# Turning the hidden block by VectorE and a round trip through DRAM instead of by TensorE, in a decoder trunk on one core

## The chip, the cores and the metric

The kernel runs on one core of one Trainium2 chip. A core has five engines with their own instruction streams (TensorE or PE for matmuls, VectorE or DVE, ScalarE or ACT, GpSimd or POOL, SyncE or SP, which here only issues DMAs), an on-chip memory SBUF of 128 partitions, a smaller accumulator memory PSUM of eight banks, and 16 DMA engines, which serve the DMAs that SP, POOL and ACT issue. The metric is the time of one execution on the device in microseconds, less being better.

## The reference

Two decoder layers on 256 tokens of width 2048, all float32. In each layer a mixer (sliding-window attention with sinks in the first, forgetting attention in the second) and a SwiGLU feed-forward network follow each other, each between two RMSNorms. The change touches only the feed-forward network:

```
def swiglu_ffn(h, w_gate_up, w_down):
    gu = h @ w_gate_up
    gate, up = gu[..., :D_FF], gu[..., D_FF:]
    return (jax.nn.silu(gate) * up) @ w_down
...
x = x + rmsnorm(swiglu_ffn(rmsnorm(x, g[2]), ...), g[3])
```

D_FF is 5632.

## The kernel before, in words

**Precision.** Each float32 matrix is split in two parts, a rounded one (`_hi`, made by ScalarE) and the remainder (`_lo`, made by VectorE by subtraction). A product is three matmuls: hi by hi, hi by lo, lo by hi (`product`, lines 1667 to 1669). All three matmuls of a product have the moving part 128x512.

**Units and steps.** The work is a row of units of 32 steps each. A step is one product of a 128x128 piece of the activations (x turned, in `a_hi`, `a_lo`) with a weight tile of 128x512. In the feed-forward part a group g of 512 hidden columns takes two units: the gate unit (part 0) and the up unit (part 1), 11 groups in a layer. Gate and up sums for the two token halves t = 0, 1 collect in PSUM banks `main[0]`, `main[1]` and `main[2]`, `main[3]`. ScalarE takes silu of the gate (line 964), VectorE multiplies by the up sum into `h_sb` (`multiply_gate`, line 1380), the first half near the end of the up unit (step 29), the second at step 1 of the next unit.

**The down product of a group in pairs.** For groups 0 to 9 the product of the hidden block with the down weights is done during the next group's two units by seven products of sums in place of eight (a Winograd scheme). The hidden block, turned (hidden index on the partitions), is cut in four quarters a11, a12, a21, a22; four sums of them (`s_sb`) are made by VectorE (`sum_hidden`) and split into `s_hi` and `s_lo`. Sums of the weights are made by DMAs that add into `down_w` (`sum_weights`, line 1594), which POOL issues; T1, T2, T3, T4 are such sums, B11, B21, B22 plain weights. The tables near line 70 say at which step of a gate unit or up unit each piece of this work stands: `PRODUCT_STEPS` (18 for the first product of a gate unit, 20, 22 and so on), `PAIR_HI` for splits of the weights, `ADD_STEPS` for adding a product to `y_sb`. Nothing of them changes but the three tables of the diff. Each engine walks through all units and steps in this written order and waits on semaphores only.

**How the hidden block is turned.** In steps 1 and 3 of the next gate unit TensorE turns it: four 128x128 transposes for each token half (`hidden_transposes`, line 1777) into `main[2]` and `main[3]`, which are free until the up unit. ScalarE splits from PSUM at steps 5 and 7 (`hidden_heads`, lines 819 and 820; a copy of one quarter goes to `h_first` in SBUF, from which the sums read it), VectorE takes the remainder (`hidden_rests`, line 1057) and the four sums (lines 1067 to 1072). TensorE waits for `s_made` before it writes the up sums into the same banks.

**The ring and the loads.** Split weights stand in a ring of 24 places (`ring_hi`, `ring_lo`); ScalarE waits for a place until TensorE has used it. SP loads raw weights to `stage`, 512 KB a DMA (line 757), and three blocks of `down_w` in each unit of the pair scheme (line 738). POOL's stream in the feed-forward part is the row of weight sums. The last group of each layer is turned in another way, which stays.

Of the kernel before, what the change touches and what calls it, by code (L numbers as in the profile page):

```python
# [302 lines left out]
def build(nc, x, positions, norm_gains, swa_w_in, swa_sinks, swa_w_out,  # L303
          fox_w_in, fox_b_f, fox_w_out, ffn_w_gate_up, ffn_w_down, out):
    with ExitStack() as ctx:
# [119 lines left out]
        h_turned, h_copied = sem("h_turned"), sem("h_copied")  # L425
# [17 lines left out]

# [67 lines left out]
        def tok(t):  # L511
            return slice(t * P, (t + 1) * P)
# [267 lines left out]
        def _(act):  # L780
# [28 lines left out]
            def hidden_heads(u, i, t):  # L809
# [109 lines left out]
            def unit(u, i):  # L919
                ffn = ffn_part(u)  # L920
                for s in range(STEPS):
# [33 lines left out]
                    if ffn:  # L955
# [10 lines left out]
                        if pair_unit(u) and part == 0 and s in HIDDEN_SPLIT:  # L966
                            hidden_heads(u, i, HIDDEN_SPLIT[s])
# [64 lines left out]
        def _(dve):  # L1032
# [20 lines left out]
            def hidden_rests(u, i, t):  # L1053

                layer, g, _ = ffn_part(u)
                dve.wait_ge(ht_hi, hidden_split(layer, g - 1, t) + 4 * i)
                nc.vector.tensor_tensor(h_lo[:, :, tok(t)], main[2 + t][:, :].rearrange("p (k m) -> p k m", k=4),
                                        h_hi[:, :, tok(t)].bitcast(F32), ALU.subtract).then_inc(ht_lo, 1)

            def sum_hidden(u, i):  # L1060

                made = 2 * pair_number(u) + 8 * i
                a11, a12, a21, a22 = (main[2 + t][:, 2 * k * P:2 * (k + 1) * P] for t in range(NT) for k in range(2))
                a21 = h_first[:, :]
                dve.wait_ge(h_copied, pair_number(u) // 2 + 1 + 2 * i)
# [890 lines left out]
```

## Time and profile before

| | |
|---|---|
| median of 3 runs (lowest, highest) | 2145.27 us (2140.26, 2147.39) |
| the profiled execution, its time | 2145.27 us |
| the profiled execution, its span | 2143.5 us |
| busy in the span: PE, DVE, ACT, POOL | 2073.6, 1672.8, 1258.2, 349.8 us |
| granted TensorE clock, mean | 0.992 |
| moved by DMA | 496.56 MB, 232 GB/s |
| feed-forward transfers: stage, down_w by POOL, down_w by SP | 352, 160 and 120 DMAs of 512 KB |

The span is the time from the first to the last recorded instruction. A busy time is the sum of an engine's instructions, overlaps counted once; idle time behind a releaser is what a group of instructions stood waiting for. Matmuls are pipelined: each shows 0.39 us, but the next starts 0.23 us after it, so starts are what to measure by.

### The profile page before, as it was taken

How to read it: one execution, taken by the hardware profiler on the slowest of the kernel's cores; microseconds unless marked ns; L12 is line 12 of the kernel's file. 1: busy time of each engine (PE TensorE's matmuls, PEld its weight loads, DVE VectorE, ACT ScalarE, POOL GpSimd, SP SyncE). 2: the span in 40 equal slices, each digit the busy share in tenths (PEclk: the TensorE clock that was granted, in tenths of full speed). 3: DMA queues.
4: the chain of work that ended last, by engine and by line, in shares of the span. 5: the costliest groups of instructions: out<-in, count | busy, mean ns of one | idle time of the engine just before them, and what ended most of it. 6: DMA issues, size and time to landing. Idle time of an engine off the chain costs nothing.

```text
span 2143.5 us, 31342 instructions
## 1 busy us (share of the span) xinstructions
PE 2073.6 (97%) x9523; PEld 1691.6 (79%) x9523; DVE 1672.8 (78%) x2859; ACT 1258.2 (59%) x2081; POOL 349.8 (16%) x475
## 2 busy tenths in 40 slices
PE   9999999999999999998999999999999999999996
PEld 7877877787777877776888887887877777877785
DVE  6798667787777877877888887667787777877875
ACT  7765665565565555655666555665565565655552
POOL 2110011111111111110152332011111111111110
PEclk9999999999999999999999999999999999999998
DMA  7699879889988898966687787679889988899873
GB/s 258 214 256 249 220 243 253 240 218 259 252 218 247 227 247 248 239 171 221 201 243 228 211 253 214 220 243 253 237 219 259 248 224 242 219 258 260 221 194 138
DMA packets 255312, 496.56 MB, mean 232 GB/s; under 512 B 17792, under 2 KB 27424, under 8 KB 253680
## 3 DMA queue, kind: packets, MB, share of 16 engines
q1 hardware_dynamic: 203648, 381.47, 55.3%
q0 software_dynamic: 51280, 113.59, 27.6%
q8 instruction: 47, 0.77, 0.1%
q14 instruction: 49, 0.40, 0.1%
q10 hardware_dynamic: 288, 0.33, 0.1%
HBM read 476.41 MB, written 18.91 MB: 231 GB/s over the span
## 4 chain that ended last, share of the span: by engine, by line
PE 74%; DMA 11%; DVE 6%; ACT 4%; issue 4%; ACTq 0%; POOL 0%; SPq 0%; DVEq 0%; POOLq 0%
PE bank L1667 24%; PE bank L1669 23%; PE bank L1668 23%; DMA down_w<-ffn_w_down 9%; DVE ring_lo L1050 3%; ACT ring_hi L795 2%; DMA stage<-ffn_w_down 1%; PE bank L1714 1%; ACT ring_hi L807 1%; PE bank L1739 1%; DVE ring_lo L1042 1%; PE bank L1777 1%; ACT h_sb L964 1%; DVE y_sb L1103 1%; PE bank L1680 1%
## 5 line engine op out<-in xcount | busy, mean ns | idle before, releaser
L1667 PE MATMUL bank<-ring_hi,a_hi 128*128 128x512 f32 x2240 | 883.4, 394 | 1.4 <-DVE ring_lo L1042 1.4
L1669 PE MATMUL bank<-ring_hi,a_lo 128*128 128x512 f32 x2240 | 873.9, 390 | 0.0
L1668 PE MATMUL bank<-ring_lo,a_hi 128*128 128x512 f32 x2240 | 873.7, 390 | 0.0
L1042 DVE SCALAR_TENSOR_TENSOR ring_lo<-stage,g_t,ring_hi 128x512 fp32r<-128x512 f32 x992 | 717.9, 756 | 83.0 <-ACT ring_hi L795 82.0
L795 ACT ACTIVATE ring_hi<-stage,g_t 128x512 fp32r<-128x512 f32 x992 | 665.7, 713 | 152.4 <-DMA stage<-ffn_w_gate_up 63.3
L807 ACT ACTIVATE ring_hi<-down_w 128x1024 fp32r<-128x1024 f32 x280 | 295.8, 1057 | 366.9 <-PE bank L1669 202.7
L1667 PEld LDWEIGHTS bank<-ring_hi,a_hi 128*128 128x128 f32 x2240 | 421.7, 188 | 94.4 <-issue 5.9
L1669 PEld LDWEIGHTS bank<-ring_hi,a_lo 128*128 128x128 f32 x2240 | 421.5, 188 | 89.0
L1668 PEld LDWEIGHTS bank<-ring_lo,a_hi 128*128 128x128 f32 x2240 | 421.9, 188 | 84.8
L1050 DVE TENSOR_TENSOR ring_lo<-down_w,ring_hi 128x1024 fp32r<-128x1024 f32 x280 | 341.2, 1219 | 128.2 <-ACT ring_hi L807 128.0
L1594 POOL DMA_DIRECT2D down_w<-ffn_w_down x160 | 191.9, 1200 | 1146.2 <-DVE ring_lo L1050 1146.2
L1103 DVE TENSOR_TENSOR y_sb<-bank,y_sb 128x512 f32<-128x512 f32 x188 | 129.3, 688 | 107.5 <-PE bank L1669 107.1
L1667 PE MATMUL bank<-ring_hi,s_hi 128*128 128x512 f32 x320 | 127.1, 397 | 35.3 <-DVE ring_lo L1050 32.9
L793 ACT ACTIVATE ring_hi<-stage 128x512 fp32r<-128x512 f32 x160 | 94.2, 623 | 93.7 <-DMA stage<-swa_w_out 33.6
L1040 DVE TENSOR_TENSOR ring_lo<-stage,ring_hi 128x512 fp32r<-128x512 f32 x160 | 104.1, 685 | 54.9 <-ACT ring_hi L793 54.6
L1669 PE MATMUL bank<-ring_hi,s_lo 128*128 128x512 f32 x320 | 125.1, 391 | 0.0
L1668 PE MATMUL bank<-ring_lo,s_hi 128*128 128x512 f32 x320 | 125.1, 391 | 0.0
L1667 PE MATMUL bank<-ring_hi,h_hi 128*128 128x512 f32 x304 | 121.7, 400 | 0.0
L1669 PE MATMUL bank<-ring_hi,h_lo 128*128 128x512 f32 x304 | 119.7, 394 | 0.0
L1668 PE MATMUL bank<-ring_lo,h_hi 128*128 128x512 f32 x304 | 119.7, 394 | 0.0
L1667 PEld LDWEIGHTS bank<-ring_hi,s_hi 128*128 128x128 f32 x320 | 60.1, 188 | 56.4 <-DVE ring_lo L1050 41.3
L884 ACT ACTIVATE prob<-prob,neg_mx 128x129 f32<-128x129 f32 (+3 forms) x128 | 56.9, 446 | 38.0 <-DVE neg_mx L1220 37.8
(171 smaller groups left out, 1401.6 us busy)
## 6 DMA issues: line engine op xcount, KB each, us to landing
stage<-ffn_w_gate_up SPq DMA_DIRECT2D x352, 512.0 KB, 5.0
down_w<-ffn_w_down POOLq DMA_DIRECT2D x160, 512.0 KB, 7.6
down_w<-ffn_w_down SPq DMA_DIRECT2D x120, 512.0 KB, 8.4
stage<-fox_w_in SPq DMA_DIRECT2D x96, 512.0 KB, 4.7
stage<-swa_w_in SPq DMA_DIRECT2D x48, 512.0 KB, 4.8
stage<-swa_w_out SPq DMA_DIRECT2D x64, 256.0 KB, 5.9
stage<-fox_w_out SPq DMA_DIRECT2D x32, 512.0 KB, 5.7
stage<-ffn_w_down SPq DMA_DIRECT2D x16, 512.0 KB, 6.3
```

The lines of the kernel that those rows point to most:

```text
L793: nc.scalar.activation(ring_hi[:, PLACE[u, j], :], src, ACT.Identity).then_inc(hi_ready, 1)
L795: nc.scalar.activation(ring_hi[:, PLACE[u, j], :], src, ACT.Identity, scale=g_t[:, row * KT + j:row * KT + j + 1]).then_inc(hi_ready, 1)
L807: nc.scalar.activation(ring_hi[:, PLACE["pair", p]:PLACE["pair", p] + 2, :], down_w[q % 2][BUFFER[k]][:, :, :], ACT.Identity).then_inc(pai ...
L884: last = nc.scalar.activation(prob[:, b, cols], prob[:, b, cols], ACT.Exp, bias=neg_mx[:, j, t:t + 1], accum_out=den[:, j, t:t + 1])
L1040: nc.vector.tensor_tensor(lo, src, hi, ALU.subtract).then_inc(lo_ready, 1)
L1042: nc.vector.scalar_tensor_tensor(out=lo, in0=src, scalar=g_t[:, row * KT + j:row * KT + j + 1], in1=hi, op0=ALU.mult, op1=ALU.subtract).th ...
L1050: nc.vector.tensor_tensor(ring_lo[:, both, :], down_w[pair_number(u) % 2][BUFFER[k]][:, :, :], ring_hi[:, both, :].bitcast(F32), ALU.subtr ...
L1103: nc.vector.tensor_tensor(dst, ps[:, :], dst, ALU.add).then_inc(pair_added, 1)
L1594: pool.dma_start(to[:, :, :], w.rearrange("(k p) n -> p k n", p=P), accum_op=ALU.add).then_inc(sum_made[k], 16)
L1667: nc.tensor.matmul(dst, hi_a, hi_w, start=start, stop=False, skip_group_check=goes_on)
L1668: nc.tensor.matmul(dst, hi_a, lo_w, start=False, stop=False, skip_group_check=goes_on)
L1669: return nc.tensor.matmul(dst, lo_a, hi_w, start=False, stop=stop, skip_group_check=goes_on)
```

## The change

The transposes of groups 0 to 9 leave TensorE. VectorE transposes 32x32 blocks of `h_sb` within each group of 32 partitions (`turn_group`, steps 0 and 2 of the gate unit) into the new buffer `h_blocks`. POOL writes `h_blocks` to DRAM (512 KB), waits until it has landed, and reads it back with four DMAs of 128 KB in which the 32-row blocks change places (`carry_hidden`); what arrives in `h_t` is the turned block in SBUF. ScalarE splits both halves in one instruction of 1024 columns at step 14, VectorE takes the remainder and the sums at step 15, and the splits of the sums stand at steps 17 and 19 instead of 10 and 12. `h_first`, its copy, and TensorE's wait for `s_made` go.

```diff
-S_HI_STEPS = {10: 0, 12: 1}
-TURNED_STEPS = {1: 0, 3: 1}
-HIDDEN_SPLIT = {5: 0, 7: 1}
+HIDDEN_SPLIT = 14
+S_HI_STEPS = {17: 0, 19: 1}
+TURNED_STEPS = (0, 2)
...
         def hidden_split(layer, g, t):
-            return layer * 2 * FG + 2 * g + t + 1
+            return layer * (GW + 2) + g + 1 + (t if g == GW else 0)
...
+        def hidden_in(to):
+            return to[:, :, :].rearrange("p k m -> p (k m)").rearrange("p (a n i) -> p n a i", a=4, i=Q)
...
-            def hidden_heads(u, i, t):
+            def hidden_heads(u, i):
                 q = pair_number(u)
                 layer, g, _ = ffn_part(u)
-                act.wait_ge(h_turned, q + t + 1 + 4 * i)
+                act.wait_ge(h_loaded, 32 * q + 64 + 128 * i)
                 if q > 0:
                     act.wait_ge(pair_done, NPROD * q + 4 * NPROD * i)
-                if t == 1:
-                    if q > 0:
-                        act.wait_ge(s_made, 2 * q + 8 * i)
-                    nc.scalar.activation(h_first[:, :], main[3][:, 0:2 * P], ACT.Identity).then_inc(h_copied, 1)
-                nc.scalar.activation(h_hi[:, :, tok(t)], main[2 + t][:, :].rearrange("p (k m) -> p k m", k=4), ACT.Identity).then_inc(ht_hi, 1)
+                nc.scalar.activation(h_hi[:, :, :].rearrange("p k (t a i) -> p (k t) a i", t=NT, i=Q), hidden_in(h_t), ACT.Identity).then_inc(ht_hi, 1)
...
-            def hidden_rests(u, i, t):
+            def turn_group(u, i, t):
                 layer, g, _ = ffn_part(u)
-                dve.wait_ge(ht_hi, hidden_split(layer, g - 1, t) + 4 * i)
-                nc.vector.tensor_tensor(h_lo[:, :, tok(t)], main[2 + t][:, :].rearrange("p (k m) -> p k m", k=4),
-                                        h_hi[:, :, tok(t)].bitcast(F32), ALU.subtract).then_inc(ht_lo, 1)
+                q = pair_number(u)
+                dve.wait_ge(hidden, 2 * (layer * FG + g - 1) + t + 1 + 4 * i)
+                if q > 0:
+                    dve.wait_ge(h_stored, 8 * q + 32 * i)
+                to = h_blocks[:, :].rearrange("p (b k t i) -> p b k t i", b=4, k=4, t=NT)[:, :, :, t, :]
+                nc.vector.transpose(to, h_sb[:, t, :].rearrange("p (k b j) -> p b k j", b=4, j=Q)).then_inc(h_turned, 1)
+
+            def hidden_rests(u, i):
+                layer, g, _ = ffn_part(u)
+                dve.wait_ge(ht_hi, hidden_split(layer, g - 1, 0) + 2 * i)
+                split = [to[:, :, :].rearrange("p k (t a i) -> p (k t) a i", t=NT, i=Q) for to in (h_lo, h_hi)]
+                nc.vector.tensor_tensor(split[0], hidden_in(h_t), split[1].bitcast(F32), ALU.subtract).then_inc(ht_lo, 1)
...
+            def carry_hidden(f):
+                pool.wait_ge(h_turned, 2 * f + 2)
+                if f > 0:
+                    pool.wait_ge(h_loaded, 64 * f)
+                pool.dma_start(h_dram, h_blocks[:, :]).then_inc(h_stored, 16)
+                pool.wait_ge(h_stored, 16 * (f + 1))
+                if f > 0:
+                    pool.wait_ge(s_made, 4 * f)
+                    pool.wait_ge(ht_lo, f + 2 * (f // GW))
+                blocks = h_dram.rearrange("(a j) (b r) -> b j a r", j=Q, b=P // Q)
+                to = h_t[:, :, :].rearrange("p k m -> p (k m)").rearrange("p (a r) -> p a r", a=P // Q)
+                for b in range(P // Q):
+                    pool.dma_start(to[Q * b:Q * (b + 1)], blocks[b]).then_inc(h_loaded, 16)
...
                         for g in range(GW):
+                            carry_hidden(GW * layer + g)
                             q = NP_LAYER * layer + 2 * g
...
                 if k == 0 and half == 0:
-                    pe.wait_ge(ht_lo, hidden_split(layer, g - 1, 1) + 4 * i)
+                    pe.wait_ge(ht_lo, hidden_split(layer, g - 1, 0) + 2 * i)
...
                             pe.wait_ge((gate_read, hidden)[part], 2 * (f - 1) + t + 1 + 4 * i)
-                            if part == 1:
-                                pe.wait_ge(s_made, 4 * (layer * GW + g) + 8 * i)
...
-                        if pair_unit(u) and ffn[2] == 0 and s in TURNED_STEPS:
-                            t = TURNED_STEPS[s]
-                            hidden_transposes(ffn[0] * FG + ffn[1] - 1, i, t, main[2 + t], h_turned)
```

`sum_hidden` reads its four quarters from `h_t` instead of the PSUM banks and `h_first`; its four operations keep their size.

Order on POOL in the feed-forward loop, before. The names `down_w0` to `down_w4` are the buffers of the weight sums; a group has the eight sums between one `down_w0` pair (T2 and T4 of the gate unit) and the next.

```order
L1594 DMA down_w0_71<-ffn_w_down 128x2x512 [waits pair_lo] x2
L1594 DMA down_w3_74<-ffn_w_down 128x2x512 [waits pair_lo]
L1594 DMA down_w4_75<-ffn_w_down 128x2x512 [waits pair_lo]
L1594 DMA down_w3_74<-ffn_w_down 128x2x512 [waits pair_lo] x2
L1594 DMA down_w0_71<-ffn_w_down 128x2x512 [waits pair_lo]
L1594 DMA down_w1_72<-ffn_w_down 128x2x512 [waits pair_lo]
```

The same group in the changed kernel, with the carry at its head:

```order
L1611 DMA h_scratch<-h_blocks_67 128x1024 [waits h_loaded,h_turned]
L1619 DMA h_t_65<-h_scratch 32x4x256 [waits ht_lo,s_made,h_stored]
L1619 DMA h_t_65<-h_scratch 32x4x256 x3
L1604 DMA down_w0_71<-ffn_w_down 128x2x512 [waits pair_lo] x2
L1604 DMA down_w3_74<-ffn_w_down 128x2x512 [waits pair_lo]
L1604 DMA down_w4_75<-ffn_w_down 128x2x512 [waits pair_lo]
```

Five DMAs and a wait for the first of them now stand ahead of the sum for T2.

Order on VectorE from the multiply of the second half (`bank3` is the up sum of the second token half) to the remainders of the hidden block, before:

```order
L1380 SCALAR_TENSOR_TENSOR h_sb_64<-bank3,pre_r,h_sb_64 128x512 [waits tile_used,gate_read]
L1036 REGISTER_ALU
L1042 SCALAR_TENSOR_TENSOR ring_lo<-stage,g_t,ring_hi 128x512 [waits hi_ready]
L1036 REGISTER_ALU
L1042 SCALAR_TENSOR_TENSOR ring_lo<-stage,g_t,ring_hi 128x512 [waits hi_ready]
L1103 TENSOR_TENSOR y_sb_60<-bank5,y_sb_60 128x512 [waits pair_added,pair_done]
L1057 TENSOR_TENSOR h_lo_63<-bank2,h_hi_62 128x4x128 [waits ht_hi]
L1048 REGISTER_ALU
L1050 TENSOR_TENSOR ring_lo<-down_w0_71,ring_hi 128x1024 [waits pair_hi]
L1057 TENSOR_TENSOR h_lo_63<-bank3,h_hi_62 128x4x128 [waits ht_hi]
```

And in the changed kernel, from the transpose of the first half:

```order
L1061 STREAM_TRANSPOSE h_blocks_67<-h_sb_64 128x16x32 [waits h_stored]
L1036 REGISTER_ALU
L1042 SCALAR_TENSOR_TENSOR ring_lo<-stage,g_t,ring_hi 128x512 [waits hi_ready]
L1388 REGISTER_ALU
L1390 SCALAR_TENSOR_TENSOR h_sb_64<-bank3,pre_r,h_sb_64 128x512 [waits tile_used,gate_read]
L1061 STREAM_TRANSPOSE h_blocks_67<-h_sb_64 128x16x32 [waits h_stored,hidden]
L1036 REGISTER_ALU
L1042 SCALAR_TENSOR_TENSOR ring_lo<-stage,g_t,ring_hi 128x512 [waits hi_ready]
```

A transpose stands on either side of the second multiply, and the remainder of the hidden block (now `h_lo` from `h_t`, 128x1024) stands further down, behind one weight tile of the next unit.

## Rows read from the trace of the kernel before

**Rows 1.** The page, parts 1, 4 and 5.
```profile
PE 2073.6 (97%) x9523; PEld 1691.6 (79%) x9523; DVE 1672.8 (78%) x2859; ACT 1258.2 (59%) x2081; POOL 349.8 (16%) x475
...
PE 74%; DMA 11%; DVE 6%; ACT 4%; issue 4%; ACTq 0%; POOL 0%; SPq 0%; DVEq 0%; POOLq 0%
...
L1667 PE MATMUL bank<-ring_hi,s_hi 128*128 128x512 f32 x320 | 127.1, 397 | 35.3 <-DVE ring_lo L1050 32.9
```

**Rows 2.** Timeline of TensorE: start us, us, line, operation, tiles; [idle before <-releaser].
```profile
758.23 0.50 PE L1667 MATMUL bank<-ring_hi,s_hi 128*128 128x512 f32 x1 [1.59 <-DVE ring_lo L1050]
...
773.12 0.39 PE L1669 MATMUL bank<-ring_hi,a_lo 128*128 128x512 f32 x1
...
774.49 0.40 PE L1667 MATMUL bank<-ring_hi,a_hi 128*128 128x512 f32 x1
...
787.21 0.39 PE L1667 MATMUL bank<-ring_hi,h_hi 128*128 128x512 f32 x1
...
795.37 0.39 PE L1667 MATMUL bank<-ring_hi,s_hi 128*128 128x512 f32 x1
...
823.80 0.50 PE L1667 MATMUL bank<-ring_hi,s_hi 128*128 128x512 f32 x1 [1.75 <-DVE ring_lo L1050]
```

**Rows 3.** Windows: length; busy of PE, PEld, DVE, ACT, POOL; PEclk, DMA share, GB/s.
```profile
300.00:953.00 653.00, 634.77 (x2819) 521.85 (x2817) 508.59 (x687) 375.46 (x523) 95.20 (x79) 1.00 0.89 240
780.00:782.00 2.00, 2.00 (x11) 1.65 (x10) 1.97 (x6) 0.36 (x1) 1.20 (x1) 1.00 1.05 391
788.00:790.00 2.00, 2.00 (x11) 1.65 (x10) 1.23 (x2) 1.23 (x2) 0.00 (x0) 1.00 0.22 84
976.00:977.00 1.00, 0.00 (x0) 0.00 (x0) 0.00 (x0) 0.00 (x0) 0.00 (x0) 1.00 0.97 354
978.00:979.00 1.00, 0.00 (x0) 0.00 (x0) 0.00 (x0) 0.30 (x1) 0.00 (x0) 0.50 1.04 432
```

**Rows 4.** Timeline of VectorE (DVE), columns as in rows 2.
```profile
773.46 0.74 DVE L1380 SCALAR_TENSOR_TENSOR h_sb<-bank,pre_r,h_sb 128x512 f32<-128x512 f32 x1
...
778.79 1.23 DVE L1050 TENSOR_TENSOR ring_lo<-down_w,ring_hi 128x1024 fp32r<-128x1024 f32 x1 [0.26 <-ACT ring_hi L807]
```

**Rows 5.** Groups by line: forms xcount | busy us, mean ns | idle before.
```profile
L1050 DVE TENSOR_TENSOR ring_lo<-down_w,ring_hi 128x1024 fp32r<-128x1024 f32 x280 | 341.2, 1219 | 128.2 <-ACT ring_hi L807 128.0
...
L807 ACT ACTIVATE ring_hi<-down_w 128x1024 fp32r<-128x1024 f32 x280 | 295.8, 1057 | 366.9 <-PE bank L1669 202.7 <-DMA down_w<-ffn_w_down 164.2
...
L1554 POOL DMA_DIRECT2D p_f<-p_scratch x64 | 35.3, 558 | 21.8 <-PE bank L1739 11.2 <-DMA p_scratch<-p_blocks 8.4 <-issue 2.2
...
L1777 PE MATMUL bank<-ident,h_sb 128*128 128x128 f32 x168 | 26.4, 281 | 24.0 <-DVE h_sb L1380 24.0
...
L1194 DVE STREAM_TRANSPOSE p_blocks<-prob 128x512 f32<-128x512 f32 x16 | 10.7, 669 | 0.0
```

**Rows 6.** Timeline of POOL, columns as in rows 2.
```profile
771.55 1.20 POOL L1594 DMA_DIRECT2D down_w<-ffn_w_down  x1 [7.68 <-DVE ring_lo L1050]
...
780.31 1.20 POOL L1594 DMA_DIRECT2D down_w<-ffn_w_down  x1 [7.56 <-DVE ring_lo L1050]
```

**Rows 7.** DMA issues: whole span (two), 779 to 782, 796 to 799; last, us to landing.
```profile
p_scratch<-p_blocks POOLq DMA_DIRECT2D x16, 384.0 KB, 3.8
p_f<-p_scratch POOLq DMA_DIRECT2D x64, 96.0 KB, 5.7
...
down_w<-ffn_w_down POOLq DMA_DIRECT2D x1, 512.0 KB, 8.3
...
down_w<-ffn_w_down POOLq DMA_DIRECT2D x1, 512.0 KB, 5.8
```

**Rows 8.** All transfers to and from p_scratch.
```profile
DMA to landing us min/median/max: 2.6/5.2/8.9
```

**Rows 9.** Timeline of TensorE at the end of the first layer.
```profile
984.47 1.11 PE L1777 MATMUL bank<-ident,h_sb 128*128 128x128 f32 x4 [10.37 <-DVE h_sb L1380]
...
987.94 0.44 PE L1667 MATMUL bank<-ring_hi,h_hi 128*128 128x512 f32 x1
```

More of the change, by code:

```diff
@@ L369, in build @@
         diag = at("diag", 40 * KB, [P, P])
+        h_blocks = at("h_blocks", 40 * KB, [P, 4 * NT * P])
         s_hi = at("s_hi", 44 * KB, [P, 4, 2, P], F32R)
@@ L372, in build @@
         s_sb = at("s_sb", 8 * KB, [P, 4, 2, P])
-        h_first = at("h_first", 40 * KB, [P, 2 * P])
         x_base = x_sb.manual_sbuf_range[0] if x_sb.manual_sbuf_range else nc.lookup_mloc(x_sb).addr
@@ L442, in build @@
         x_dram = nc.dram_tensor("x_scratch", (SEQ, D), F32, kind="Internal").ap().rearrange("(t p) n -> p t n", p=P)
+        h_dram = nc.dram_tensor("h_scratch", (P, 4 * NT * P), F32, kind="Internal").ap()
         cum_dram = nc.dram_tensor("cum_scratch", (NH, SEQ), F32, kind="Internal").ap()
@@ L965, in unit @@
                                                  scale=pre_r[:, t:t + 1]).then_inc(gate_read, 1)
-                        if pair_unit(u) and part == 0 and s in HIDDEN_SPLIT:
-                            hidden_heads(u, i, HIDDEN_SPLIT[s])
+                        if pair_unit(u) and part == 0 and s == HIDDEN_SPLIT:
+                            hidden_heads(u, i)
                         if pair_unit(u) and part == 0 and s in S_HI_STEPS:
@@ L1051, in rest_pair @@
                                         ring_hi[:, both, :].bitcast(F32), ALU.subtract).then_inc(pair_lo, 1)
-            def hidden_rests(u, i, t):
+            def turn_group(u, i, t):
                 layer, g, _ = ffn_part(u)
-                dve.wait_ge(ht_hi, hidden_split(layer, g - 1, t) + 4 * i)
-                nc.vector.tensor_tensor(h_lo[:, :, tok(t)], main[2 + t][:, :].rearrange("p (k m) -> p k m", k=4),
-                                        h_hi[:, :, tok(t)].bitcast(F32), ALU.subtract).then_inc(ht_lo, 1)
+                q = pair_number(u)
[9 more added lines that the diff above has]
+                nc.vector.tensor_tensor(split[0], hidden_in(h_t), split[1].bitcast(F32), ALU.subtract).then_inc(ht_lo, 1)
             def sum_hidden(u, i):
                 made = 2 * pair_number(u) + 8 * i
-                a11, a12, a21, a22 = (main[2 + t][:, 2 * k * P:2 * (k + 1) * P] for t in range(NT) for k in range(2))
-                a21 = h_first[:, :]
-                dve.wait_ge(h_copied, pair_number(u) // 2 + 1 + 2 * i)
-                s_to = [s_sb[:, n].rearrange("p k m -> p (k m)") for n in range(4)]
+                whole = h_t[:, :, :].rearrange("p k m -> p (k m)").rearrange("p (a k t i) -> p k t a i", a=4, k=4, t=NT)
+                a11, a12, a21, a22 = (whole[:, 2 * k:2 * k + 2, t] for t in range(NT) for k in range(2))
+                s_to = [s_sb[:, n].rearrange("p k (a i) -> p k a i", i=Q) for n in range(4)]
                 nc.vector.tensor_tensor(s_to[0], a21, a22, ALU.subtract).then_inc(s_made, 1)
@@ L1356, in unit @@
                         if pair_unit(u) and part == 0:
-                            if s - 1 in HIDDEN_SPLIT:
-                                hidden_rests(u, i, HIDDEN_SPLIT[s - 1])
-                            if s - 2 in HIDDEN_SPLIT and HIDDEN_SPLIT[s - 2] == 1:
+                            if s in TURNED_STEPS:
+                                turn_group(u, i, TURNED_STEPS.index(s))
+                            if s == HIDDEN_SPLIT + 1:
+                                hidden_rests(u, i)
                                 sum_hidden(u, i)
@@ L1772, in down_pair, with hidden_transposes @@
                 last.then_inc(pair_done, 1)
-            def hidden_transposes(f, i, t, to, signal):
-                pe.wait_ge(hidden, 2 * f + t + 1 + 4 * i)
+            def hidden_transposes(f, t):
+                pe.wait_ge(hidden, 2 * f + t + 1)
                 for k in range(4):
-                    last = nc.tensor.transpose(to[:, k * P:(k + 1) * P], h_sb[:, t, k * P:(k + 1) * P], ident[:, :])
-                last.then_inc(signal, 1)
+                    last = nc.tensor.transpose(xt_ps[t][:, k * P:(k + 1) * P], h_sb[:, t, k * P:(k + 1) * P], ident[:, :])
+                last.then_inc(ht_last, 1)
             def forget_gate():
```

4 lines of the change are left out of this document (2 added, 2 removed).

## The prediction

> **What bounds the kernel now.** I read the busy table and the chain first, then the costliest groups, then one period of the feed-forward loop in the timelines, then the DMA answers. TensorE is busy 97% of the span and carries 74% of the chain that ended last; DMA carries 11% of it [rows 1]. So a microsecond of TensorE work in the feed-forward loop is worth nearly a microsecond, as long as nothing else becomes late. TensorE has one regular wait per feed-forward group: the 320 matmuls with s_hi stand idle 35.3 us in total for a down_w remainder of VectorE [rows 1], some 1.7 us for each of 20 groups. One group (a gate unit and an up unit) lasts 65.6 us: the product that waits in the up unit is there at 758.23 in one group and at 823.80 in the next [rows 2]. The transfers are close behind: over the first layer's feed-forward stretch the DMA engines are busy 0.89 of the time at 240 GB/s, and 1.05 in the very microseconds in which the new transfers will run (780 to 782) [rows 3].
>
> **The change part by part.** There are 20 groups to which it applies (10 in each layer). I work one out, the one whose gate unit begins at about 772 us, and multiply.
>
> *Transposes that leave TensorE.* Two blocks of four go. From the start of the matmul ahead of the first block to the start of the second L1667 behind it pass 1.37 us (773.12 to 774.49), and four start-to-start steps without a block would be 4 x 0.23 = 0.91 [rows 2]. A block costs 0.46 us, a group 0.92, the program 18.4 us. These lie on the path. The product that first needs the transposed hidden block starts at 787.21 [rows 2], so TensorE will be there at 787.21 - 0.92 = 786.3.
>
> *The new route of the hidden block.* VectorE multiplies the second half at 773.46 [rows 4]. Ahead of that now stands one 128x512 stream transpose, and one behind it, 0.67 us each [rows 5]. VectorE has no idle time at 771.5 to 774, so the second multiply ends at 773.46 + 0.67 + 0.74 = 774.87 and the second transpose about 775.5. POOL started its next issue 0.3 us after VectorE's release (778.79 + 1.23 = 780.02, then 780.31) [rows 4, 6], so the 512 KB store to DRAM starts at 775.8. POOL is free by then: its last issue started at 771.55 and took 1.20 [rows 6].
>
> The trace has no such store here. The nearest rows are the 16 stores of p_scratch, 384 KB each, at a median of 3.8 us, and their 64 reloads of 96 KB at 5.7; over all 80 the extremes are 2.6 and 8.9 us and the median 5.2 [rows 7, 8]. They were taken in the attention stretch. The contention here is read from the weight sums: the one issued at 780.31 landed after 8.3 us, a like one issued at about 797 after 5.8 [rows 7]. I add that 2.5 to 3.8: the store takes 6.3 and lands at 782.1. POOL then issues four loads; with 0.3 for the release the first starts at 782.4 and, at 0.56 an issue [rows 5], the fourth at 784.1. For its landing I take the 5.2, under the loads' own 5.7, because the DMA engines are nearly idle from 788 (share 0.22) [rows 3]: 789.3. ScalarE splits 128x1024 in 1.06 and VectorE takes the remainder in 1.22 [rows 5]: 791.5. TensorE stands from 786.3 to 791.5, **5.2 us** in a group, 104 us in the program. With 2.6 for both transfers the remainder is ready at 785.3 and the stall is nothing; with 8.9 for both it is ready at 797.9 and the stall is 11.6.
>
> *The clock.* When TensorE stood for 10.37 us at 974, its granted clock was still 1.00 (2.4 GHz) in the window 976 to 977 and 0.50 (1.2 GHz) in 978 to 979; work resumed at 984.47 and ran slowly to 987.94 [rows 3, 9]. In those 3.47 us lay one transpose block and six matmuls, which take 0.46 + 6 x 0.23 = 1.84 at the full clock: 1.6 us lost. A stall of 5.2 lies between the present ones of 1.7, in a loop whose page shows the full clock, and that one. I charge 1.3 us, most of one such loss, in every group: 26 us. Its bounds are 0 and 1.6.
>
> *What moves with it.* ScalarE loses the copy to h_first and turns two splits of 512 columns into one of 1024; it stands ahead of 18 later splits of the unit, but those waited for TensorE's ring places before, so they shift with TensorE. VectorE has a tighter end of the unit: after the remainder stand four sums and two remainders of s, some 2.8 us, before it adds the first product. TensorE needs the first of them two products after its restart, and its products follow each other every 2.72 us (787.21 to 795.37 in three) [rows 2], 5.4 us later, so they cost nothing; the lag is made up in VectorE's short waits, and I put it at nothing, at most 0.5 us in a group. POOL's weight sum for T2 now stands behind the fourth load: it was issued at 780.31 [rows 6] and will be at 784.6, lands with 8.3 at 792.9, and is split by 795.2; its product was at 795.37 [rows 2] and will be at 799.7 with the stall. Hidden, and also in the case without a stall, where POOL is only 0.5 us late. The DMA engines get 1.05 MB more in a group, 4.4 us at 240 GB/s, against 0.11 x 65.6 = 7.2 us that are free [rows 3]: it fits, but just where the engines are full. The wait of the up unit for s_made goes and ended nothing.
>
> *Sum.* -18.4 + 104 + 26 = +112 us. The profiled execution took 2145.27 us, 1.8 more than its span, and it is also the median of the three runs shown: 2257 us.
>
> **The rule that weighs against my store.** The trace comes first: 512 KB from POOL needed 5.8 and 8.3 us, and 384 KB 3.8 [rows 7]. The Trainium skill, "DMA: Bandwidth & Descriptors", section "Anatomy of one DMA — SWDGE (gpsimd) path", puts a DMA issued by POOL at about 2.0 us fixed plus its bytes at 436 GB/s, an estimate of 3.2 us for the store and 2.3 for the last load. By those figures the stall would be about nil. The rows of this stretch stand well above that rule, so I keep it as a rival only, priced below from rows.
>
> **The rivals.**
> *Faster: the round trip fits in the gap.* If both transfers land in 2.6 us, the smallest of the 80 [rows 8], the remainder is ready at 785.3, before TensorE comes at 786.3, and only the 18.4 us are left: 2127. It decides at the sum of both landings: up to 6.2 us there is no stall, and between 6.8 and 7.5 the stall eats the saving to within what can be measured. For it speaks that the early half of the stretch has quiet engines at times; against it that the store queues behind the weight sum issued at 771.55 on POOL's own queue, and beside three down_w loads of SP.
> *A small stall with the clock kept.* Store 3.8, loads 5.2: ready at 789.1, a stall of 2.8, no clock loss, +1.9 in a group, +37 in all: 2182. It needs the store to be as quick as in attention.
> *Both transfers take what a weight sum takes there, 8.3 us.* Ready at 796.7, a stall of 10.4, +1.6 for the clock: +11.1 in a group, 2367. For it speaks the DMA share of 1.05 [rows 3]; against it that the burst is over at 788.
> *The saving does not arrive* because the period is set by the weight sum that TensorE waits for in the up unit. That sum is released by a split which itself waits for TensorE's ring places, so the whole loop shifts with TensorE; I give it little. It would make the quick round trip a case of no change: 2145.
>
> **How the numbers follow.** Forecast (stall about 4 to 8 us with some clock loss) 0.52; small stall 0.22; both transfers slow 0.12; faster 0.09; no change 0.05. So faster by over 0.3% (some 6 us, about what a measurement of this kernel can tell) has 0.09, within it 0.05, slower 0.86. The range goes from a stall of 1.9 without clock loss (+20, 2165) to one of 8.3 with 1.6 (+180, 2325); outside stay the faster cases and the upper part of the slow transfers.
>
> **What would show it.** The matmuls from h_sb at L1777 fall from 168 to 8. A new wait at the first product of each gate unit (h_hi of L1667) for VectorE's h_lo, 20 times, 5.2 us each; the store's median landing near 6.3 and that of the loads near 5.2; ScalarE waiting for h_t from DRAM; matmuls above 0.6 us behind the wait if the clock falls. The up unit's wait should stay near 1.7. If the h_lo wait is absent or under 0.9 us, the forecast is wrong in its main term; if it is there and the transfers are not what is long, in its place.

## The result, and the profile after

| | before | after |
|---|---|---|
| median (lowest, highest), 4 runs each | 2146.33 us (2140.26, 2148.15) | 2304.76 us (2300.84, 2306.23) |
| the profiled execution: time, span | 2145.27, 2143.5 us | 2301.34, 2299.5 us |
| granted TensorE clock, mean | 0.992 | 0.961 |

The ratio is 1.0741, with a 95% interval of 1.0715 to 1.0767. The change costs 158 us. 2257 us was forecast, with a range of 2165 to 2325.

The page of the changed kernel, from its parts 1, 4, 5 and 6; these lines answer to [rows 1, 7]:

```profile
PE 2101.8 (91%) x9363; PEld 1705.4 (74%) x9363; DVE 1691.6 (74%) x2879; ACT 1251.4 (54%) x2041; POOL 407.7 (18%) x575
...
PE 48%; DMA 21%; issue 14%; DVE 8%; ACT 5%; POOL 4%; ACTq 0%; DVEq 0%; POOLq 0%; SPq 0%
...
L1693 PE MATMUL bank<-ring_hi,h_hi 128*128 128x512 f32 x304 | 133.5, 439 | 129.5 <-DVE h_lo L1068 129.5
...
h_scratch<-h_blocks POOLq DMA_DIRECT2D x20, 512.0 KB, 7.3
```

TensorE's share of the chain falls from 74% to 48%, that of DMA grows from 11% to 21%. One new wait stands out: the first product with `h_hi` stands 129.5 us for VectorE's `h_lo`. TensorE's busy time grew although it has 160 instructions fewer, which already says that it ran slowly somewhere.

The waits of TensorE (engine, line waited for: us in total, times, longest us):

```profile
PE bank L1693 <- DVE h_lo L1068: 129.5, 20, 14.1
PE bank L1693 <- DVE ring_lo L1050: 34.5, 20, 2.5
```

The new wait occurs 20 times, once in each group. The old wait for a down_w remainder, 32.9 us, is where it was [rows 1].

One group, on the timelines of POOL, ScalarE, VectorE and TensorE in turn, columns as in [rows 2]:

```profile
837.06 0.59 POOL L1611 DMA_DIRECT2D h_scratch<-h_blocks  x1 [3.45 <-DVE h_blocks L1061]
844.52 2.22 POOL L1619 DMA_DIRECT2D h_t<-h_scratch  x4 [6.87 <-DMA h_scratch<-h_blocks]
846.73 1.26 POOL L1604 DMA_DIRECT2D down_w<-ffn_w_down  x1
...
850.85 1.06 ACT L820 ACTIVATE h_hi<-h_t 128x1024 fp32r<-128x1024 f32 x1 [11.69 <-DMA h_t<-h_scratch]
...
851.94 1.23 DVE L1068 TENSOR_TENSOR h_lo<-h_t,h_hi 128x1024 fp32r<-128x1024 f32 x1 [11.47 <-ACT h_hi L820]
...
847.26 0.39 PE L1695 MATMUL bank<-ring_hi,a_lo 128*128 128x512 f32 x1
853.40 0.77 PE L1693 MATMUL bank<-ring_hi,h_hi 128*128 128x512 f32 x1 [5.75 <-DVE h_lo L1068]
853.97 0.63 PE L1694 MATMUL bank<-ring_lo,h_hi 128*128 128x512 f32 x1
...
856.96 0.48 PE L1695 MATMUL bank<-ring_hi,a_lo 128*128 128x512 f32 x1
857.27 0.39 PE L1693 MATMUL bank<-ring_hi,a_hi 128*128 128x512 f32 x1
```

The path of the forecast can be read off step by step. The store starts at 837.06 and is there by 844.5. The four loads are issued by 846.7, and the last one lands by 850.85. Split and remainder follow, and TensorE starts again at 853.40 after 5.75 us. Then nine matmuls take 3.87 us (853.40 to 857.27), where 9 x 0.23 = 2.07 was usual: 1.8 us lost to the clock. Read in this way, the 20 restarts of the program lose 1.4 to 2.9 us each, 42 us in all.

The same in windows of the changed kernel, columns as in [rows 3]:

```profile
848.00:850.00 2.00, 0.00 (x0) 0.00 (x0) 0.00 (x0) 0.00 (x0) 0.00 (x0) 1.00 0.90 166
850.00:852.00 2.00, 0.00 (x0) 0.00 (x0) 0.06 (x1) 1.15 (x2) 0.00 (x0) 0.58 1.09 201
853.00:857.00 4.00, 3.60 (x9) 2.85 (x10) 3.97 (x9) 2.79 (x5) 0.00 (x0) 0.50 0.12 11
```

The granted clock falls during the wait and stays at 0.50 (1.2 GHz) in the four microseconds from 853 to 857. The DMA share is still 0.90 and 1.09 in the stretch that had 0.22 before (788 to 790 there is 849 to 851 here, counted from the store) [rows 3].

### The profile page after: what moved, and what is told of

Same layout as the page of the kernel before. It is cut to its first block, busy times and chain, and to the rows that moved or that the text cites. A ratio compares the mean times of both kernels' runs of the same rounds, so it can differ in the third digit from the quotient of the medians.

```text
span 2299.5 us, 31127 instructions
## 1 busy us (share of the span) xinstructions
PE 2101.8 (91%) x9363; PEld 1705.4 (74%) x9363; DVE 1691.6 (74%) x2879; ACT 1251.4 (54%) x2041; POOL 407.7 (18%) x575
## 3 DMA queue, kind: packets, MB, share of 16 engines
q1 hardware_dynamic: 203648, 381.47, 51.7%
## 4 chain that ended last, share of the span: by engine, by line
PE 48%; DMA 21%; issue 14%; DVE 8%; ACT 5%; POOL 4%; ACTq 0%; DVEq 0%; POOLq 0%; SPq 0%
PE bank L1693 15%; PE bank L1694 15%; PE bank L1695 15%; DMA down_w<-ffn_w_down 8%; DMA h_scratch<-h_blocks 6%; DMA h_t<-h_scratch 4%; DVE ring_lo L1050 3%; ACT ring_hi L799 2%; POOL down_w L1604 2%; POOL h_t L1619 1%; DVE ring_lo L1042 1%; DMA stage<-ffn_w_down 1%; DVE h_lo L1068 1%; PE bank L1740 1%; ACT ring_hi L811 1%
## 5 line engine op out<-in xcount | busy, mean ns | idle before, releaser
L1693 PE MATMUL bank<-ring_hi,h_hi 128*128 128x512 f32 x304 | 133.5, 439 | 129.5 <-DVE h_lo L1068 129.5
L1068 DVE TENSOR_TENSOR h_lo<-h_t,h_hi 128x1024 fp32r<-128x1024 f32 x20 | 24.5, 1225 | 236.9 <-ACT h_hi L820 236.9
L1693 PEld LDWEIGHTS bank<-ring_hi,h_hi 128*128 128x128 f32 x304 | 63.8, 210 | 150.4 <-issue 97.7
L1693 PE MATMUL bank<-ring_hi,s_hi 128*128 128x512 f32 x320 | 128.1, 400 | 36.9 <-DVE ring_lo L1050 34.5
L820 ACT ACTIVATE h_hi<-h_t 128x1024 fp32r<-128x1024 f32 x20 | 21.1, 1056 | 244.5 <-DMA h_t<-h_scratch 244.5
L1694 PE MATMUL bank<-ring_lo,h_hi 128*128 128x512 f32 x304 | 129.7, 427 | 0.0
L1695 PE MATMUL bank<-ring_hi,h_lo 128*128 128x512 f32 x304 | 129.2, 425 | 0.0
```

Source lines behind the costliest of these rows:

```text
L1068: nc.vector.tensor_tensor(split[0], hidden_in(h_t), split[1].bitcast(F32), ALU.subtract).then_inc(ht_lo, 1)
L1693: nc.tensor.matmul(dst, hi_a, hi_w, start=start, stop=False, skip_group_check=goes_on)
L1694: nc.tensor.matmul(dst, hi_a, lo_w, start=False, stop=False, skip_group_check=goes_on)
L1695: return nc.tensor.matmul(dst, lo_a, hi_w, start=False, stop=stop, skip_group_check=goes_on)
```

## The experiments

All are edits of the changed kernel. Each ratio is against the kernel before, run beside it on the same chip; the changed kernel has 1.0741. A loss to the clock is read off TensorE's timeline as above: the time that matmuls take beyond 0.23 us each.

**no_carry**: the exchange is cut out, so the blocks stay at their old places and the result is not that of the reference. The same holds for the two runs behind it.

```diff
-                            carry_hidden(GW * layer + g)
...
-                act.wait_ge(h_loaded, 32 * q + 64 + 128 * i)
+                act.wait_ge(h_turned, q + 2 + 4 * i)
...
-                nc.vector.tensor_tensor(split[0], hidden_in(h_t), split[1].bitcast(F32), ALU.subtract).then_inc(ht_lo, 1)
+                nc.vector.tensor_tensor(split[0], hidden_in(h_flat), split[1].bitcast(F32), ALU.subtract).then_inc(ht_lo, 1)
```

> The changed kernel without the store to DRAM and the four reloads: ScalarE and VectorE read h_blocks itself, so the exchange of the 32-row blocks is left out of the computation. VectorE's two transposes and the later places of the splits stay. Theory L (the loss is the latency of the two chained transfers beyond the gap before the first product, plus the slow clock behind it; the missing TensorE transposes gain 18 us): no wait of the first product for h_lo, about 2128 us, some 0.85% under the kernel before. Rival V (VectorE's two more transposes and its tighter gate unit cost time by themselves): over 2150 us.

Measured: 2129.88 us, ratio 0.9924 (0.9898 to 0.9951). The transposes leave TensorE, VectorE takes its own, and the gain is 16 us, close to the 18.4 of the sum. All of the loss is in the carry. Its wait for down_w remainders, for the next run:

```profile
PE bank L1692 <- DVE ring_lo L1052: 36.9, 21, 3.0
```

**carry_unawaited**: `carry_hidden` stays, and the readers take `h_flat` (that is `h_blocks`) as above, so nobody waits for what it brings.

> As no_carry, but the store and the four reloads run as in the changed kernel, POOL waiting for the store; only nobody waits for h_t, ScalarE and VectorE read h_blocks (the exchange of the blocks is left out of the computation). Theory L: within 0.3% of no_carry, about 2130 us, since 1.05 MB more in a group fits in the idle share. Rival B (the added bytes and POOL's blocked queue delay the weights): at least 20 us over no_carry, seen as longer waits for down_w in the up unit, perhaps 2160 to 2250.

Measured: 2207.28 us, ratio 1.0277 (1.0247 to 1.0307), a miss by 77 us and inside its rival's range. The largest wait of its TensorE (columns as above):

```profile
PE bank L1695 <- DVE ring_lo L1052: 85.1, 33, 9.8
```

and POOL's timeline in one group:

```profile
802.68 0.59 POOL L1613 DMA_DIRECT2D h_scratch<-h_blocks  x1 [3.45 <-DVE h_blocks L1063]
810.33 2.22 POOL L1621 DMA_DIRECT2D h_t<-h_scratch  x4 [7.06 <-DMA h_scratch<-h_blocks]
812.54 1.26 POOL L1606 DMA_DIRECT2D down_w<-ffn_w_down  x1
```

The wait for down_w remainders is 85.1 us, against 36.9 in no_carry. The weight sum for T2 is issued 9.9 us behind the store's issue; in the kernel before it came 4.5 us after that moment (775.8 to 780.31) [rows 6]. Either that late issue or the 1.05 MB more in each group is the cause. The next run tells them apart.

**sum_first_unawaited**: the same, with one line moved within `carry_hidden`.

```diff
                 pool.dma_start(h_dram, h_blocks[:, :]).then_inc(h_stored, 16)
+                sum_weights(q, T2)
                 pool.wait_ge(h_stored, 16 * (f + 1))
```

> As in carry_unawaited the block exchange runs but nobody waits for h_t: the splits and sums read h_blocks, so the exchange between 32-row blocks is left out of the computation. The one difference: POOL issues the weight sum for T2 right behind the store, before it waits for the store's landing, so T2's sum is issued some 1 us after the store (803.9 instead of 812.5 in that frame) as the kernel before has it. Theory Q (POOL, standing for the store, delays T2's sum and its product): 2135 us, within 2128 to 2150, the ring_lo waits of TensorE back from 85 to 37 to 50 us, all but the first one of a layer under 2.5 us. Rival B (the 1.05 MB more per group and the crowd on the DMA engines make the weight sums late): 2190 to 2207, the ring_lo waits stay near 80.

Measured: 2132.04 us, ratio 0.9911 (0.9890 to 0.9932). The same wait of TensorE:

```profile
PE bank L1696 <- DVE ring_lo L1052: 40.0, 21, 4.2
```

and POOL in one group:

```profile
772.50 0.58 POOL L1613 DMA_DIRECT2D h_scratch<-h_blocks  x1 [3.46 <-DVE h_blocks L1063]
775.52 1.18 POOL L1606 DMA_DIRECT2D down_w<-ffn_w_down  x1 [2.44 <-DVE ring_lo L1052]
780.24 2.26 POOL L1622 DMA_DIRECT2D h_t<-h_scratch  x4 [3.54 <-DMA h_scratch<-h_blocks]
```

All 77 us are gone while every byte still moves: the time is that of no_carry within the two intervals. So POOL's standing for its own store cost them, by delaying the sum queued behind it, and the bytes alone cost nothing that can be measured.

**sum_first**: the same line moved, in the changed kernel with all its waits.

> The changed kernel with all its waits and its full computation, but the weight sum for T2 issued between the store and POOL's wait for the store. Theory Q says the late T2 sum is hidden behind the h_lo stall here, so nothing is gained by it, and the four loads now stand behind 512 KB more on POOL's queue, 1 to 2 us later each: stall 7.5 to 8.5 instead of 6.5 us in a group, 2305 + 20 to 40 = 2325 to 2345. If the loads don't queue behind the sum: 2305, h_lo waits still 130. Rival B': T2's lateness adds to the stall also in the changed kernel: 2260 to 2280.

Measured: 2338.89 us, ratio 1.0869 (1.0849 to 1.0889), as the theory had it. The waits for `h_lo` grow from 129.5 to 171.0 us, since the loads now take 6.5 us (median) in place of 4.3:

```profile
PE bank L1694 <- DVE h_lo L1068: 171.0, 20, 13.7
```

The waits for remainders are 36.8 us, against 34.5 in the changed kernel, so the earlier sum gains nothing. The late T2 sum is hidden behind the stall there, and moving it up costs instead.

**busy_wait**: TensorE fills the wait with work of no use. The wait for `hidden` in the edit makes sure that nobody still needs the PSUM bank it writes.

```diff
                 if k == 0 and half == 0:
+                    pe.wait_ge(hidden, 2 * (layer * FG + g) + 4 * i)
+                    for _ in range(20):
+                        nc.tensor.matmul(main[3][:, :], a_hi[:, 0, 0:P], a_hi[:, 0:2, :].rearrange("p k m -> p (k m)"), start=True, stop=True)
                     pe.wait_ge(ht_lo, hidden_split(layer, g - 1, 0) + 2 * i)
```

> The changed kernel with 20 matmuls of 128x512 more (4.5 us, into a free PSUM bank, read by nobody) ahead of TensorE's wait for h_lo in each gate unit. They fit within nearly all of the waits of 4.2 to 14.1 us. Theory L with the clock as a term of its own: the granted clock stays at full speed and the time falls by about 40 us to 2265 (2255 to 2275). Rival (the slow clock behind the wait is covered by slack elsewhere): 2300 to 2310.

Measured: 2266.36 us, ratio 1.0568 (1.0522 to 1.0614), clock 0.986 in place of 0.961. More instructions, 37 us less (0.0173 of 2146): that is the clock's part of the loss, about 1.9 us in a group. By the two intervals it could be 26 to 48 us. The timelines agree: the loss behind the `h_lo` waits falls from 42 to 10 us. These 10 stand behind the 40.7 us of waiting that are left, 18 times:

```profile
PE bank L1693 <- DVE h_lo L1068: 40.7, 18, 7.8
```

**later_products**: the gate unit's products come at the end of the gate unit.

```diff
-PRODUCT_STEPS = ({18: 0, 20: 1, 22: 2, 24: 3, 26: 4, 29: 5}, {8: 0, 11: 1, 14: 2, 17: 3, 20: 4, 24: 5})
+PRODUCT_STEPS = ({24: 0, 25: 1, 26: 2, 28: 3, 29: 4, 31: 5}, {8: 0, 11: 1, 14: 2, 17: 3, 20: 4, 24: 5})
```

> The changed kernel with the products of the gate unit at steps 24, 25, 26, 28, 29, 31 in place of 18, 20, 22, 24, 26, 29. TensorE comes to the first product six steps, 4.1 us, later with the same work. Theory L: the wait of 6.5 us in the mean falls to about 2.4 and most of the clock loss goes: 2304.8 - 82 - 35, about 2190 us (2175 to 2215). Rival B or V (bytes or VectorE are what costs): no gain, 2290 to 2310, or worse by the bunching of the products.

Measured: 2265.5 us, ratio 1.0550 (1.0521 to 1.0579), 75 us above the expected 2190, and below the rival's range too. The `h_lo` waits fall to 26.0 us, but those for down_w remainders rise from 34.5 to 79.0, and 17.3 us for `y_sb` stand where 2.5 stood. The clock gives nothing back: the loss behind the `h_lo` waits falls from 42 to 6 us, and the one behind the waits for remainders grows from 7 to 45.

**later_by_three**: the gate unit's products at steps 21, 22, 24, 25, 27, 30.

> The changed kernel (round trip through DRAM, full computation) with the same shift of the products by two to three steps. Stall per group 6.5 - 2.5 = 4.0 us, h_lo waits 130 - 50 = 80; if the clock loss stays whole as long as there is a stall of 4 us: 2305 - 50 = 2255 (2245 to 2265). Rival: the loss moves to the ring_lo wait as in later_products (79 us there) and the time stays at 2265 to 2285.

Measured: 2272.51 us, ratio 1.0584 (1.0567 to 1.0600). The `h_lo` waits are 80.6 us as expected, those for remainders rise from 34.5 to 50.6, so a third of the 49 us is given back, and the time is in the rival's range. The clock loss again moves with the waits, from 42 to 37 us behind `h_lo` and from 7 to 21 behind the remainders. The reason that the rival gave, splits that wait for ring places, is not the last link. One such wait, on the timelines of POOL, ScalarE and TensorE:

```profile
797.16 1.20 POOL L1604 DMA_DIRECT2D down_w<-ffn_w_down  x1 [4.99 <-DVE ring_lo L1050]
...
806.91 1.06 ACT L811 ACTIVATE ring_hi<-down_w 128x1024 fp32r<-128x1024 f32 x1 [5.66 <-DMA down_w<-ffn_w_down]
...
809.27 0.50 PE L1693 MATMUL bank<-ring_hi,s_hi 128*128 128x512 f32 x1 [2.60 <-DVE ring_lo L1050]
```

In all 20 of these waits the split had stood for a weight sum of POOL, as in the kernel before, and POOL for an earlier remainder of VectorE, which frees the buffer. Here the sum is issued 9.5 us before TensorE comes to wait, in the kernel before 10.2 (the wait at 823.80 [rows 2]). That this goes back to ring places freed later I read from the order alone.

**loads_later**: SP's three down_w loads (1.5 MB), issued 0.9 us ahead of the store, move behind one stage load.

```diff
-LOADS_AT = (3, 3)
+LOADS_AT = (3, 4)
```

> The changed kernel (round trip through DRAM, full computation) with one number changed: the three down_w loads (1.5 MB) that SP issues about 0.9 us ahead of the store are moved behind the next stage load, which in the changed kernel is itself issued at once and the one after it some 10 to 17 us later. Theory C (the store is long because it shares the DMA engines with this burst): the store lands in 4 to 5 us instead of 7.3, the stall falls from 6.5 to 3.5 to 4.5 us in a group, 2305 - 45 - 5 = 2255 (2240 to 2270). Rival S (the store's time comes from POOL's own queue, where it stands 4 to 5 us behind a 512 KB weight sum, and from the stage loads): the store stays above 6.5, h_lo waits 120 to 135, 2295 to 2310.

Measured: 2321.07 us, ratio 1.0798 (1.0767 to 1.0829), worse than the changed kernel. Its DMA issues (median us to landing last) and its new wait:

```profile
h_scratch<-h_blocks POOLq DMA_DIRECT2D x20, 512.0 KB, 6.1
h_t<-h_scratch POOLq DMA_DIRECT2D x80, 128.0 KB, 5.8
...
PE bank L1693 <- DVE h_lo L1068: 150.8, 20, 12.7
```

The store lands 1.2 us earlier, and the loads, which now meet that burst, 1.5 us later. The medians sum to 11.9 against 11.6, but TensorE's path goes through the last of the four loads, and that one takes 6.9 us here (median of 20) against 4.8 in the changed kernel. So 1.2 us are gained and 2.1 lost, and the `h_lo` waits grow from 129.5 to 150.8 us. Both theories failed: the crowd does count, but moving it by one place moved the delay and added to it.

**store_by_act**: ScalarE issues the store at step 4.

```diff
+                        if pair_unit(u) and part == 0 and s == CARRY_STEP:
+                            store_hidden(u, i)
```

> The changed kernel (full computation) with the 512 KB store issued by ScalarE at step 4 of the gate unit in place of POOL; POOL still waits for it and issues the four loads. Theory P (the store stands behind the weight sum on POOL's own queue, issued 4.7 us ahead of it and landing after 6.9, so some 2.2 us of its 7.3 are that queue): it lands in about 5 us, the stall falls from 6.5 to about 4.3 us in a group, 2305 - 45 - 5 = 2255 (2245 to 2270). Theory C (what counts is the backlog of bytes on the shared DMA engines, whatever the queue): the landing stays at 6.5 to 7.5 us, h_lo waits 120 to 140 us, 2290 to 2315.

Measured: 2307.37 us, ratio 1.0766 (1.0738 to 1.0793). Store 6.6 us, loads 5.2 (the last of four 5.9); `h_lo` waits 133.6 us, within theory C:

```profile
h_scratch<-h_blocks ACTq DMA_DIRECT2D x20, 512.0 KB, 6.6
h_t<-h_scratch POOLq DMA_DIRECT2D x80, 128.0 KB, 5.2
```

So the prediction's remark that the store is long because it queues behind a weight sum on POOL's own queue explains at most 0.7 us, and it gained nothing. The Trainium skill, "DMA: Bandwidth & Descriptors", section "Issuing engines are not separate DMA queues", says that whichever engine issues, all DMAs run interleaved on the same 16 engines, and a second issuer saves only the time to issue. This run agrees: the store lands 0.7 us sooner and the last load 1.1 us later, and the waits are 4 us longer in the whole program.

**one_hop**: no DRAM and no POOL wait between two transfers. Eight DMAs of 32 KB by ScalarE at step 4 and eight by POOL carry the blocks from SBUF to SBUF.

```diff
+                for b in (0, 1):
+                    for a in range(P // Q):
+                        act.dma_start(to[Q * b:Q * (b + 1), a, :], src[Q * a:Q * (a + 1), b, :]).then_inc(h_loaded, 16)
...
-                pool.dma_start(h_dram, h_blocks[:, :]).then_inc(h_stored, 16)
-                pool.wait_ge(h_stored, 16 * (f + 1))
...
+                for b in (2, 3):
+                    for a in range(P // Q):
+                        pool.dma_start(to[Q * b:Q * (b + 1), a, :], src[Q * a:Q * (a + 1), b, :]).then_inc(h_stored, 16)
```

> Full computation. The block exchange goes from SBUF to SBUF in 16 DMAs of 32 KB (1 KB rows), eight issued by ScalarE at step 4 of the gate unit and eight by POOL, with no DRAM, no store to wait for and no POOL wait between. The landing is 8 issues after the second transpose: 775.8 + 8 x 0.56 = 780.3 on POOL, + 3 to 5 us = 783.3 to 785.3, split 1.06, remainder 1.22: h_lo ready at 785.6 to 787.6 in the frame of the prediction, TensorE comes at 786.3: stall 0 to 1.3 us. Time: 2128 + 0 to 26 + 10 for ScalarE's 4.5 us of issues and the 4.5 us by which T2's sum is later = 2138 (2128 to 2170). Rival B (it is the crowd on the DMA engines, not the number of hops): landings of 7 us or more, stall 3 to 5 us with clock loss, 2200 to 2250.

Measured: 2205.06 us, ratio 1.0243 (1.0220 to 1.0265). Its DMA issues (KB each, median us to landing):

```profile
h_t<-h_blocks ACTq DMA_DIRECT2D x160, 32.0 KB, 6.1
h_t<-h_blocks POOLq DMA_DIRECT2D x160, 32.0 KB, 5.6
```

and the timeline of TensorE in one group:

```profile
810.91 0.73 PE L1707 MATMUL bank<-ring_hi,h_hi 128*128 128x512 f32 x1 [2.22 <-DVE h_lo L1085]
811.43 0.63 PE L1708 MATMUL bank<-ring_lo,h_hi 128*128 128x512 f32 x1
...
813.99 0.57 PE L1708 MATMUL bank<-ring_lo,a_hi 128*128 128x512 f32 x1
814.40 0.39 PE L1709 MATMUL bank<-ring_hi,a_lo 128*128 128x512 f32 x1
```

One hop saves two thirds of the loss (0.0498 of 0.0741), but a DMA of 32 KB still takes 5.6 to 6.1 us there, not 3 to 5. The stall is 51.7 us (20 times), 2.6 in the mean and not 0 to 1.3, and the time lies in the range of rival B and not in 2128 to 2170. The stall can bring its own clock loss: eight matmuls take 3.49 us after a wait of only 2.2 us, where 8 x 0.23 = 1.84. It does not always. Another group of the same run:

```profile
880.13 0.47 PE L1707 MATMUL bank<-ring_hi,h_hi 128*128 128x512 f32 x1 [2.58 <-DVE h_lo L1085]
880.44 0.39 PE L1708 MATMUL bank<-ring_lo,h_hi 128*128 128x512 f32 x1
...
882.02 0.39 PE L1709 MATMUL bank<-ring_hi,a_lo 128*128 128x512 f32 x1
```

After this longer wait eight matmuls take 1.89 us. Of the 20 `h_lo` waits, 12 are followed by slow matmuls and 8 are not; the loss is 23 us in all, 1.2 in the mean.

**one_hop_later** has the products of later_by_three, **one_hop_loads_later** the loads of loads_later.

> one_hop (full computation, SBUF to SBUF in 16 DMAs) with the gate unit's six products at steps 21, 22, 24, 25, 27, 30 instead of 18, 20, 22, 24, 26, 29. TensorE then comes to the first product 3 x 0.82 = 2.5 us later in the group, and in one_hop the wait there was 1.2 to 3.4 us except for the first group of a layer (6.4, 6.0). Theory: the h_lo waits fall from 51.7 to under 12 us, the clock loss (0.978 there) mostly goes, time 2205 - 40 - 20 = 2145 (2135 to 2165): level with the kernel before. Rival: as in later_products, the splits of the weights, which wait for ring places that TensorE frees later, become late, the ring_lo wait grows by 1 to 2 us in a group and the time stays at 2165 to 2190.

> one_hop (16 DMAs from SBUF to SBUF, full computation) with the same move of SP's three down_w loads. Theory C: the 32 KB DMAs land in 3.5 to 4.5 us instead of 5.6 to 6.1, the stall falls from 2.6 to about 0.8 us in a group, time 2205 - 40 = 2165 (2140 to 2175). Rival: the loads come too late for the split of B11 at step 24 and for the weight sums built on them, the ring_lo waits of TensorE rise above 60 us, and the time stays at 2195 to 2215.

Measured: 2184.88 us, ratio 1.0181 (1.0167 to 1.0195), and 2201.52 us, ratio 1.0251 (1.0233 to 1.0269). In the first the `h_lo` waits fall to 11.6 us and those for down_w remainders rise from 35.6 to 61.8: its rival had the time and the size of the wait, and two thirds of the 40 us come back as the other wait. The clock loss goes over too, from 23 to 4 us behind `h_lo` and from 9 to 25 behind the remainders. In the second the landings stay at 6.0 and 5.6 us, against theory C, and the waits for remainders at 34.7, against its rival's reason, though the time is in the rival's range. No version with the full computation came below the kernel before; no_carry, which leaves the exchange out, is 0.8% below it.

## Why the prediction came out as it did

**What bounds the kernel, and the sign: right.** TensorE's saved work is worth nearly its full time (no_carry: -16 us against -18.4), and the hidden block arrives after it is wanted.

**The balance of the profiled executions.** The time grew by 156 us, the forecast said 112. The `h_lo` waits are 129.5 where 104 stood (+25.5), the clock about 43 where 26 stood (+17), and the other waits and the ends of matmuls give the last 2. The 43 is what is left of 156 when 129.5, the saved 18.4 and those 2 are taken off; busy_wait gives 37 directly, and the 20 restarts, read one by one, 42.

**The path to the store: right.** In the group above TensorE reached the wait 10.4 us after the store's issue (837.06 to 847.5); the forecast had 10.5 (775.8 to 786.3).

**The store and the loads: nearly right in sum, less so apart.** Store 6.3 forecast, 7.3 measured (median of 20). For the last of the four loads 5.2 was forecast, and it took 4.8 (median of 20; all 80 have a median of 4.3). In an ordinary group the stall is 5.8 us against 5.2 ((129.5 - 14.1 - 10.4) / 18). The step mis-sized was "the store takes 6.3": I added the sums' own spread to a price from attention, and the median of all weight sums that POOL issued in the kernel before, 7.6 for the same 512 KB, would have been nearer. The reason given for the loads, idle engines from 788 on, failed too: the share there is now 0.90 and 1.09, with the loads and the weight sum issued behind them under way. loads_later and store_by_act show that what is taken from the store is given back by the last load, and more.

**The first group of each layer: missed.** Its waits are 14.1 and 10.4 us; together they are 12.9 us above two ordinary groups (24.5 - 2 x 5.8), half of the 25.5. I worked one group out and multiplied. Why it is longer I read from the trace only. TensorE came to the wait 5.7 us after the store's issue in the first layer and 6.8 in the second, where the other groups have 10.4 and more. In the first layer the transfers were slow as well: the store landed after 8.2 us and the last load after 7.3.

**The clock: mechanism right, size wrong.** "A stall of 5.2 lies between the present ones of 1.7 ... and that one. I charge 1.3" assumed a loss that grows with the wait. That is not what the restarts show: 1.8 us are lost after 5.75 us, 1.6 were after 10.37 [rows 9], 2.1 after 14.1, and in one_hop 1.65 after 2.2. The mean cost of 1.9 (busy_wait) to 2.1 (the balance) lies above the upper bound of 1.6 that was given. "The clock kept" of the small-stall rival would have held in part only: one_hop has such stalls, 2.6 us in the mean, and loses clock behind 12 of its 20 (mean clock 0.978).

**POOL's sum for T2: hidden, as forecast, and worth more than was seen.** In the changed kernel the stall hides the late sum, as the prediction says (sum_first gained nothing). It is issued 9.9 us behind the store's issue in carry_unawaited and 9.7 in the group above, where the forecast had 8.8 (784.6 - 775.8) and the kernel before 4.5. The other half of the sentence, "and also in the case without a stall, where POOL is only 0.5 us late", is about landings of 2.6 us, and no run has those, so it stays untested. What no case of the prediction had is a slow store with no stall to cover it. carry_unawaited is that case, and there the late sum costs 77 us by itself, nearly 4 us in a group. Of the 77 us, 48 are waits for remainders (85.1 - 36.9): 28 of the 85.1 stand before T2's own product, 17 of them in the first group of each layer, and 21 more than in no_carry before a later sum that I had not counted (the one of the up unit, from about 1.7 to 3.0 in a group). The rest goes with a lower clock, 0.977 against 0.990.

**The bytes: right.** "It fits": sum_first_unawaited moves all of them and stands at no_carry's time. They count only through the landing times of transfers that somebody waits for.

**The rule I weighed.** By the figures of the Trainium skill, "DMA: Bandwidth & Descriptors", section "Anatomy of one DMA — SWDGE (gpsimd) path", the store would take an estimated 3.2 us. It took 7.3. The measurement decides: beside other transfers (DMA share 1.03 to 1.11 from 837 to 844.5) that price was short by more than half.

## What to carry to other kernels

Price a transfer on a critical path by the landing of its own size in its own stretch, and ask what fills the quiet stretch after it once its bytes are added. When an engine that issues DMAs is made to wait for one, everything queued behind it is late too, and a larger stall can hide that until the stall is mended. A short wait of TensorE can cost three quarters of its length again in clock (1.65 us after 2.2), so shortening it without removing it gives less than it seems, and a wait that is moved to another place takes its clock loss with it (later_products, one_hop_later).

## What was not expected of the hardware

The granted clock fell after waits of very different length, and the length alone did not decide it. In the changed kernel 20 waits of 4.15 to 14.1 us cost 1.4 to 2.9 us each, in no order of length. In one_hop 13 waits lie between 2.17 and 2.58 us; 9 of them lost clock and 4 did not, the longest among the 4. In the kernel before, 17 of the 20 waits of 0.6 to 2.4 us for a down_w remainder were followed by matmuls at the usual pace, and three (1.82, 2.27 and 2.37 us) were not:

```profile
560.46 0.50 PE L1667 MATMUL bank<-ring_hi,s_hi 128*128 128x512 f32 x1 [2.27 <-DVE ring_lo L1050]
...
562.00 0.63 PE L1669 MATMUL bank<-ring_hi,s_lo 128*128 128x512 f32 x1
```

What decides it these runs do not show. The fall need not come at once either. The changed kernel, after its shortest wait:

```profile
781.24 0.47 PE L1693 MATMUL bank<-ring_hi,h_hi 128*128 128x512 f32 x1 [4.15 <-DVE h_lo L1068]
781.55 0.39 PE L1694 MATMUL bank<-ring_lo,h_hi 128*128 128x512 f32 x1
...
782.38 0.63 PE L1694 MATMUL bank<-ring_lo,h_hi 128*128 128x512 f32 x1
...
785.37 0.44 PE L1695 MATMUL bank<-ring_hi,a_lo 128*128 128x512 f32 x1
```

TensorE starts again at full pace and drops to 1.2 GHz only 0.8 us later, until 785.4. And DMAs of 32 KB (medians of 5.6 to 6.1 us) landed no sooner than those of 128 KB in the other kernels (3.9 to 6.7). They are not quite alike: the small ones go from SBUF to SBUF, 16 at a time and in the crowded stretch in which the others have their store.
